# RWKV's matrices of three units: copied by ScalarE, masked by VectorE and GpSimd in place

### What is the reference?

```python
def rwkv7_scan(r, w, k, v, a, b):
    def step(state, xs):
        r_t, w_t, k_t, v_t, a_t, b_t = xs
        sa = jnp.einsum('bhvk,bhk->bhv', state, a_t)
        state = state * w_t[:, :, None, :] + sa[..., None] * b_t[:, :, None, :] + v_t[..., None] * k_t[:, :, None, :]
        return state, jnp.einsum('bhvk,bhk->bhv', state, r_t)
...
wkv = rwkv7_scan(r, w_f, k, v, a_vec, b_vec) + flip_t(
    rwkv7_scan(flip_t(r), flip_t(w_b), flip_t(k), flip_t(v), flip_t(a_vec), flip_t(b_vec)))
```

### What does the change do?

For the units 1 to 3 (the first one stays as it was) ScalarE copies each head's bank to SBUF and frees it; VectorE masks only the first matrix of four heads in one instruction, in place; GpSimd masks the other three matrices of four heads in one instruction, in place.

```diff
         if 0 < n < len(RK_UNITS):
-            masked_vector(k, e, n, range(0, 4))
+            masked_first_vector(k, e, n, range(0, 4))
...
         if 0 < n < len(RK_UNITS):
-            masked_vector(k, e, n, range(4, RK_HEADS))
+            masked_first_vector(k, e, n, range(4, RK_HEADS))
...
+def masked_first_vector(k, e, n, heads):
+
+    nc, V = k.nc, k.V
+    tag, d = ("rk", *RK_UNITS[n]), RK_UNITS[n][0]
+    first = e.M[n % 2][:, heads[0]:heads[-1] + 1, 0, :]
+    V.wait_ge(("M_copied", *tag, heads[-1]))
+    nc.vector.tensor_tensor(first, first, k.table(f"rk_mask{d}")[:, 0:P].unsqueeze(1).to_broadcast([P, len(heads), P]), ALU.mult
+                            ).then_inc(*V())
...
+def copied_scalar(k, e, n, heads):
+    nc, A, tag = k.nc, k.A, ("rk", *RK_UNITS[n])
+    A.wait_ge(("decayed", 1) if n < 2 else ("o", "rk", *RK_UNITS[n - 2]))
+    for h in heads:
+        A.wait_ge(("M", *tag, h))
+        nc.scalar.activation(e.M[n % 2][:, h].rearrange("p a b -> p (a b)"), k.bank("M", *tag, h), ACT.Copy
+                             ).then_inc(*A("free", "M", *tag, h))
+    A.same("M_copied", *tag, heads[-1])
...
         for i in range(len(LEVELS) - 1):
+            if 0 < n < len(RK_UNITS):
+                copied_scalar(k, e, n, range(4 * i, 4 * i + 4))
             if n:
                 level_scalar(k, v, tag, i)
...
             level_gpsimd(k, e.inverse_dn, ("dn", d), e.NT, d, i)
+    for n in range(1, len(RK_UNITS)):
+        masked_gpsimd(k, e, n)
     k.G.same("mixer_done", 0, "G")
+
+
+def masked_gpsimd(k, e, n):
+    nc, G = k.nc, k.G
+    tag, d = ("rk", *RK_UNITS[n]), RK_UNITS[n][0]
+    for h0 in (0, 4):
+        rest = e.M[n % 2][:, h0:h0 + 4, 1:4, :].rearrange("p h a b -> p h (a b)")
+        G.wait_ge(("M_copied", *tag, h0 + 3))
+        nc.gpsimd.tensor_tensor(rest, rest, k.table(f"rk_mask{d}")[:, P:4 * P].unsqueeze(1).to_broadcast([P, 4, 3 * P]), ALU.mult
+                                ).then_inc(*G())
+    G.same("M_masked", *tag)
```

### What does the profiler show before the change?

How to read it: one execution, slowest core, us unless ns; L and a number is a source line. 1 busy time by engine, 2 the same in 40 slices (tenths; PEclk the granted TensorE clock), 3 DMA queues, 4 the chain that set the end, 5 groups by cost and what they waited for, 6 DMA issues and landing times.

```text
span 1716.7 us, 25083 instructions
## 1 busy us (share of the span) xinstructions
PE 1622.2 (94%) x10568; PEld 1423.3 (83%) x10568; DVE 1126.3 (66%) x1910; ACT 779.3 (45%) x1320; POOL 55.7 (3%) x52
## 2 busy tenths in 40 slices
PE   7999999999999999999999999899889899999997
PEld 7988888898889888888888889886789878885466
DVE  5586556555565865456555577744699878976676
ACT  4546435444454554344444455333231336745235
POOL 0000011000000000110000000100000000000000
PEclk9999999999999999999999989996999999999899
DMA  8553334555545534344556633100002056440142
GB/s 272 163 169 113 123 123 159 171 189 184 184 154 176 160 122 123 111 146 161 185 183 195 226 106 117 50 1 0 1 1 99 1 196 186 133 141 15 46 134 106
DMA packets 151185, 220.00 MB, mean 128 GB/s; under 512 B 6230, under 2 KB 110686, under 8 KB 150432
## 3 DMA queue, kind: packets, MB, share of 16 engines
q1 hardware_dynamic: 151072, 218.39, 39.9%
HBM read 217.31 MB, written 1.06 MB: 127 GB/s over the span
## 4 chain that ended last, share of the span: by engine, by line
PE 77%; DVE 14%; ACT 5%; DMA 2%; issue 1%; SPq 0%; DVEq 0%
PE bank L388 19%; PE bank L390 18%; PE bank L389 18%; DVE weights_low L364 4%; PE bank L2055 3%; PE bank L887 3%; PE bank L3385 2%; PE bank L2146 1%; ACT weights_high L351 1%; PE bank L2112 1%; PE bank L2343 1%; PE bank L3346 1%; DMA place<-w_in_dram 1%; PE bank L3406 1%; PE bank L3395 1%
## 5 line engine op out<-in xcount | busy, mean ns | idle before, releaser
L364 DVE TENSOR_TENSOR weights_low<-place,weights_high 128x1024 fp32r<-128x1024 f32 (+2 forms) x387 | 449.9, 1206 | 180.0 <-ACT weights_high L351 179.2
L351 ACT ACTIVATE weights_high<-place 128x1024 fp32r<-128x1024 f32 (+2 forms) x387 | 378.5, 1031 | 132.2 <-DMA place<-w_in_dram 39.9
L388 PE MATMUL bank<-hT_high,weights_high 128*128 128x256 f32 x1152 | 336.0, 292 | 2.7 <-DVE hT_low L485 1.8
L390 PE MATMUL bank<-hT_high,weights_low 128*128 128x256 f32 x1152 | 328.0, 285 | 0.0
L389 PE MATMUL bank<-hT_low,weights_high 128*128 128x256 f32 x1152 | 326.6, 283 | 0.0
L388 PEld LDWEIGHTS bank<-hT_high,weights_high 128*128 128x128 f32 x1152 | 220.1, 191 | 8.5 <-DVE hT_low L485 2.6
L389 PEld LDWEIGHTS bank<-hT_low,weights_high 128*128 128x128 f32 x1152 | 220.7, 192 | 0.6
L390 PEld LDWEIGHTS bank<-hT_high,weights_low 128*128 128x128 f32 x1152 | 219.3, 190 | 0.0
L389 PE MATMUL bank<-weights_low,branchT_high 128*128 128x512 f32 x256 | 101.9, 398 | 0.0
L388 PE MATMUL bank<-weights_high,branchT_high 128*128 128x512 f32 x256 | 101.2, 395 | 0.2
L390 PE MATMUL bank<-weights_high,branchT_low 128*128 128x512 f32 x256 | 100.6, 393 | 0.0
(11 more groups left out here) (429 smaller groups left out, 3365.3 us busy)
## 6 DMA issues: line engine op xcount, KB each, us to landing
place<-w_in_dram SPq DMA_DIRECT2D x48, 1024.0 KB, 5.3
place<-w_up_dram SPq DMA_DIRECT2D x32, 1024.0 KB, 5.6
place<-w_down_dram SPq DMA_DIRECT2D x32, 1024.0 KB, 4.9
place<-even_w_in_dram SPq DMA_DIRECT2D x17, 1024.0 KB, 5.3
place<-w_out_dram SPq DMA_DIRECT2D x16, 1024.0 KB, 5.1
place<-odd_w_in_dram SPq DMA_DIRECT2D x16, 1024.0 KB, 5.4
place<-w_branch_dram SPq DMA_DIRECT2D x12, 1024.0 KB, 5.0
place<-ple_gate_dram SPq DMA_DIRECT2D x8, 1024.0 KB, 5.3
```

Of the source, the lines that this page charges most:

```text
L351: nc.scalar.activation(high[:, lo:hi], self.raw[p % SLOTS][:, lo:hi], ACT.Copy).then_inc(*A("high", p, j))
L364: nc.vector.tensor_tensor(low[:, lo:hi], self.raw[p % SLOTS][:, lo:hi], high[:, lo:hi].bitcast(FP32), ALU.subtract).then_inc(*V())
L388: nc.tensor.matmul(out, left[0], right[0], start=first, stop=False)
L390: return nc.tensor.matmul(out, left[1], right[0], start=False, stop=last)
```

### How fast was the old version?

| | |
|---|---|
| time, median of 3 (lowest to highest) | 1725.93 us (1722.46 to 1733.97) |
| profiled execution: own time, span | 1717.98 us, 1716.7 us |
| busy over the span: PE, DVE, ACT, POOL | 94%, 66%, 45%, 3% |
| chain that ended last: PE, DVE, ACT | 77%, 14%, 5% |
| 1252 to 1289 us (37 us): PE, DVE, ACT, POOL busy | 33.84, 35.30, 7.06, 0.00 us |
| 1289 to 1326 us (37 us): PE, DVE, ACT, POOL busy | 36.63, 33.59, 7.15, 0.00 us |

### Faster or slower?

The kernel now needs 0.62% more time.

The changed kernel took 1734.45 us (median of 20 runs, 1728.02 to 1740.19) against 1725.44 us for the kernel before, run beside it. The ratio, estimated from all these runs, is 1.0062, 95% interval 1.0045 to 1.0079: 10.7 us slower, between 7.8 and 13.6 us (the two medians differ by 9.0 us).

The account below looks back on a forecast made before the run. The prediction took TensorE to set the pace in the three changed units, so shed VectorE work was not itself time saved. Delays of 3 + 1 + 1 = 5 us over 1725.9 us gave 1731 us, range 1722 to 1741.

Parts of the forecast that it names:

- the 3.6 us of VectorE work that each unit sheds: In the three changed units, less VectorE masking, not itself time saved as TensorE sets the pace; if all counted, 11 us gained.
- ScalarE's head copies wait for the decay's last product: In the unit starting near 1258 us, four copies wait until 1258.08 us, delaying the level's second products to near 1261.2 us.
- the unit 3 us later: Forecast delay of the first changed unit, from ScalarE's late head copies and the level's bank copies queued behind them.
- the inverse's block is masked about when it was: In the next two units, copies follow the matmuls as they land, so this masking keeps about its earlier time.
- The sums that start at 1299.30 us need every masked block: In the third unit, TensorE's sums wait for GpSimd's masks, beginning only at 1300.0 or 1301.2 us.
- the 0.7 to 1.9 us forecast for each of these two units: Shift of the next two changed units because sums, and the inverse's rows behind them, wait for GpSimd; summed as 1 each.
- The named way to a clear loss: GpSimd takes some 10 us per block beside busy VectorE, holding sums about 9 us per unit: 1755 us; over 1% slower, chance 0.08.
- That 3.4 us: Forecast length of GpSimd's multiplication of 1536 elements, scaled by elements from 2.27 us for 1024.
- The sum, 5 us: Total forecast loss over the three changed units, 3 + 1 + 1 us over 1725.9 us.
- the one for ScalarE's queue: The 3 us term for the first changed unit, where the level's bank copies stand behind four head copies.

### Why was the prediction right in its direction and half of the size?

The main cause of the 10.7 us is an order of start between GpSimd and VectorE. ScalarE's last copy released VectorE's short mask and GpSimd's multiplication at once; GpSimd then got in ahead of VectorE's next multiplication, which has two inputs in SBUF and so stood still until GpSimd was done: 3.81 us in place of 1.23 us, in each of three units, right ahead of the matmuls that start the next substitution. With GpSimd's work left out the kernel was 2.4 us over the one before instead of 10.7 us; with that work kept but released by VectorE, so that this multiplication began first, it was again 2.4 us over. The second cause is ScalarE's queue in unit 1, the second of four: the four copies of the heads' banks waited there for the decay's last product, two bank copies of the level stood behind them, and TensorE idled 5.77 us for these. Without GpSimd's work this unit still came 4.8 us late, and the others not at all. By the trace that is the rest: without GpSimd's work, putting the level's copies ahead of the heads' shortened the units' stretch from 99.9 to 94.5 us, and the ratio to the kernel before fell from 1.0014 (0.9994 to 1.0034) to 0.9983 (0.996 to 1.0006), intervals that still overlap, so by the time alone this part is not shown; with GpSimd's work as it was, the same order gave no clear gain (1.0056).

- That the 3.6 us of VectorE work that each unit sheds "are not by themselves time saved" was right. With GpSimd's work left out and the queue's order mended, VectorE had 10.0 us less to do in the stretch of the units, and the stretch was 0.8 us shorter than before.
- That in the first unit to change (unit 1) ScalarE's head copies wait for the decay's last product, and the level's copies stand behind them: the mechanism was right, its size off. The prediction had the level's second products start near 1261.2 us, and they did at 1261.6 us, in an execution that came 0.8 us later to this point. It put the unit 3 us later; the matmuls that start the unit's substitution came 6.5 us later, and 4.8 us later without GpSimd's work. What was not counted: behind the late copies TensorE had 32 matmuls left where 16 were left before, so the next heads' matrices came at 1267.44 us instead of 1260.84 us. VectorE's stall made the other 1.7 us.
- That in the next two units "the inverse's block is masked about when it was" was right of the copies: without GpSimd's work the units 2 and 3 took 31.6 and 29.8 us from one such start to the next, as before (31.7 and 29.8 us).
- "The sums that start at 1299.30 us need every masked block" is the step that failed: it let TensorE's sums `a_sums` of the third unit wait for GpSimd's masks. Those sums belong to the unit before: the code calls them with n - 1, and their matrices had been masked a unit earlier. TensorE never waited for GpSimd in the changed kernel; the sums began at 1306.63 us, before GpSimd's record ended at 1307.52 us. GpSimd's masks had about a unit's time to spare, and the cost came by another way: GpSimd made VectorE stand still, and nobody waited for its result. That the 0.7 to 1.9 us forecast for each of these two units lies near the 1.6 and 2.6 us measured is chance.
- The named way to a clear loss, GpSimd taking 10 us beside a busy VectorE, did not come: its records are 3.41 us, all six. It was VectorE that paid. That 3.4 us had been forecast for such a record, from a median of 2.27 us for 1024 elements, is chance too: both figures hold waiting, the multiplication alone took 2.91 us for 1536 elements and 2.00 us for 1024.
- The sum, 5 us, was half of 10.7 us, because the term for VectorE's stall was not in it at all (7.8 of the 12.4 us in the units' stretch) and the one for ScalarE's queue was 3 us in place of 4.8 us; the range to 1741 us held the 1734.45 us.

The Trainium skill, page "SBUF — State Buffer", section "SBUF: two separate sides", says that GpSimd and VectorE share one port pair under an exclusive lock: a VectorE instruction with two SBUF inputs and a GpSimd instruction that reads SBUF exclude each other, and whichever starts first holds the pair to its end. The traces agree: 1.23 us became 3.81 us where GpSimd was ahead; where VectorE was ahead GpSimd's row was 3.95 us instead of 2.91 us; the reduction with one input ran beside GpSimd in 1.9 us either way.

### What carries over to other kernels?

Work given to GpSimd is not free because GpSimd is idle: look at which VectorE instructions start while it runs, and whether they have two inputs in SBUF and lie on the path. Here an event that released both engines let GpSimd in behind VectorE's first instruction and ahead of its second, all six times; releasing GpSimd by VectorE's own last instruction ahead of the critical one took back some 8 us without removing any work. And before copies are put into an in-order queue, ask what stands behind them there: four copies that waited for a late product held up two that did not need it.

### What was unexpected of the hardware?

- A GpSimd record holds its waiting too. The same multiplication of 128 x 1536 is 2.91 us where it started ahead of VectorE's multiplication, 3.41 us where VectorE's short mask had 0.6 us left, and 3.82 to 3.95 us behind a multiplication of 1.2 us. The kernel before showed both sides of this, in GpSimd's six multiplications of 128 x 1024, which spread from 2.00 to 3.05 us: the two of 3.05 and 3.04 us start 0.05 us behind a VectorE multiplication with two SBUF inputs, and beside the one of 2.54 us a VectorE multiplication of 1.22 us took 3.02 us. The spread of these rows was the sign that could have been followed up before the change.

```profile
1069.06 1.23 DVE L2453 TENSOR_TENSOR place<-place,place 128x1024 f32<-128x1024 f32 x1
1069.11 3.05 POOL L3155 TENSOR_TENSOR place<-place,place 128x1024 f32<-128x1024 f32 x1 [318.43 <-DVE place L2654]
...
1090.79 2.54 POOL L3155 TENSOR_TENSOR place<-place,place 128x1024 f32<-128x1024 f32 x1 [18.63 <-PE bank L2055]
1091.39 3.02 DVE L364 TENSOR_TENSOR weights_low<-place,weights_high 128x1024 fp32r<-128x1024 f32 x1
```

- A VectorE record holds it as well: the engine counts as busy for 3.81 us in an instruction that needs 1.23 us, so its busy time rose by 4 us while its instructions became fewer.
- After the units, the granted clock differed between the profiled executions, from 0.75 to 1.00, and that stretch took 39.0 us at 0.75 and 30.5 us at 1.00. Differences of a few us between single executions are better read in the stretch that the kernels change than in the span.
